# Pooling ahead of the projection, and unsplit weights, in the second layer of a two-layer backbone kernel

## What was changed

Pooling moves ahead of the projection: `(m - ug)` of the projection is the projection of `(m - x)` of the normed input without shift, for all 1024 input channels. The edit:

- Layer 1's tiles leave `weight_tiles()` for `late_tiles()`, are loaded in pairs (1 MB, `load_late`) into `w_two`, and go to PE as plain fp32 with no halves. ACT and POOL convert no late tile, and DVE has no share of `w_lo`.
- `xn` is `x1` times gain and root, with no shift (`xn_set`). ACT copies each block's own 128 columns with the shift added to `own`, for z.
- `box` sums size after size, each from the sums of the size before: one addition across, one down, edge copies, the product with 1/count, the subtraction of `xn` into `pm[g % 2]`. Sizes go 2, 4, 8, 16, now over 8 blocks of input channels per size.
- z, u and pool are computed with channels on partitions and 128 own tokens as columns: `LATE_STEPS` sets the order. u needs `pm`, pool needs ACT's copy `um` of u, and wd uses the gated `y2` straight as weights; the turns are gone. `pool_scale` comes as 16 columns of `vec` and not as a broadcast of 1 MB.
- SP loads the first five pairs between the projection tiles of layer 0 from the tenth tile on, with `cmask` and `inv` ahead of them, and the next four once those tiles' slots are free.
- Nothing ahead of layer 0's output projection changes.

The core of the diff:

```diff
+LATE_STEPS = (("z", 0), ("z", 1), ("u", 0), ("z", 2), ("u", 1), ("pool", 0), ("z", 3), ("u", 2), ("pool", 1), ("wd", 0), ("u", 3),
+              ("pool", 2), ("wd", 1), ("pool", 3), ("wd", 2), ("wd", 3))
...
+            def load_late(i):
+                s = LATE_SLOT[i]
+                if i >= RING_LATE:
+                    wait_late(sp, i - RING_LATE)
+                elif s < RING:
+                    wait_used(sp, TILES[len(TILES) - RING_LATE + i])
+                sp.dma_start(w_two[s][:], tiles[len(TILES) + 2 * i:len(TILES) + 2 * i + 2].rearrange("t p d -> p t d")
+                             ).then_inc(w_landed[s], 16)
...
+            for b in range(first, len(TILES)):
                 load(TILES[b])
                 if b >= first + 4 and more < len(ada_later):
                     ada_next(more)
                     more += 1
+                if b == first + 5:
+                    RP.wait(sp, ("za", KB - 1))
+                    sp.wait_ge(y_done, HEADS)
+                    sp.dma_start(cmask[:], cmask_in.partition_broadcast(P)).then_inc(c_cm, 16)
+                    sp.dma_start(inv[:], inv_in.rearrange("g n -> (g n)").partition_broadcast(P)).then_inc(c_cm, 16)
+                    sp.wait_ge(y_low, KB)
+                if b >= first + 5 and late < RING_LATE - RING:
+                    load_late(late)
+                    late += 1
...
+            for i in range(late, RING_LATE):
+                load_late(i)
             RE.read(sp, ("wo", KB - 1))
             sp.wait_ge(more_used, len(ada_later))
             sp.dma_start(g1_bc[:], ada_b1.partition_broadcast(P)).then_inc(c_b1, 16)
-            sp.dma_start(p_scale[:], scale_in.partition_broadcast(P)).then_inc(c_last, 16)
             sp.dma_start(f_g[:], fg_in.partition_broadcast(P)).then_inc(c_last, 16)
+            for i in range(RING_LATE, LATE_PAIRS):
+                load_late(i)
...
+                if n in ("z", "u"):
+                    dst = RE.take(pe, (n, g))
+                    if n == "u":
+                        pe.wait_ge(pm_done, g + 1)
+                    src = own if n == "z" else pm[g % 2]
+                    for m in range(4):
+                        if m % 2 == 0:
+                            two = late_pair()
+                        for k in range(KB):
+                            if (n, g, m) == ("z", 0, 0):
+                                pe.wait_ge(own_done, k + 1)
+                            ins = pe.matmul(dst[:, m * P:(m + 1) * P], two[:, m % 2, k * P:(k + 1) * P], src[:, k, :],
+                                            start=(k == 0), stop=(k == KB - 1))
...
+                    two = late_pair()
+                    for m in range(4):
+                        for k in range(4):
+                            c = slice(k % 2 * 512 + m * P, k % 2 * 512 + (m + 1) * P)
+                            ins = pe.matmul(dst[:, m * P:(m + 1) * P], two[:, k // 2, c], um[g % 2][:, k, :],
+                                            start=(k == 0), stop=(k == 3))
...
+                        ins = pe.matmul(ps[3][:, half, :], y2[g % 2][:, m, :], src[:, m % 2, half * 512:half * 512 + 512],
+                                        start=(g == 0 and m == 0), stop=(last and m == 3))
...
-            highs_to(LATE + RING - 1)
...
             for k in range(KB):
+                dve.scalar_tensor_tensor(xn[:, k, :], x1[:, k, :], gain[:, 2, k:k + 1], rs1[:], ALU.mult, ALU.mult)
+                dve.drain().then_inc(xn_set, 1)
+
+            def box(g, src, first, rows, width):
+                w = WINDOWS[g]
+                half, wide = w // 2, width - w // 2
+                lo, hi = (-1, 0) if w == 2 else (-w // 4, w // 4)
...
+                dve.tensor_tensor(across, src[:, :, 0:wide], src[:, :, half:half + wide], ALU.add)
+                dve.drain()
...
+                dve.tensor_tensor(rows_of(at_v(a, b)), rows_of(at_h(a + lo, b + lo)), rows_of(at_h(a + hi, b + hi)), ALU.add)
+                if to_first < a:
+                    dve.tensor_copy(rows_of(at_v(to_first, a - 1)), rows_of(at_h(to_first + hi, a - 1 + hi)))
+                if to_last > b:
+                    dve.tensor_copy(rows_of(at_v(b + 1, to_last)), rows_of(at_h(b + 1 + lo, to_last + lo)))
+                dve.drain()
+                if g >= 2:
+                    RE.wait(dve, ("u", g - 2))
...
+                dve.tensor_tensor(grid, at_v(0, GRID_H - 1)[:, :, :, c:c + OWN_W], share, ALU.mult)
+                dve.drain()
+                dve.tensor_tensor(grid, grid, of_own(xn), ALU.subtract)
+                dve.drain().then_inc(pm_done, 1)
...
+            level = box(0, *level)
             dve.wait_ge(c_b1, 16)
             for half in range(2):
...
+            for g in range(1, GROUPS):
+                level = box(g, *level)
+            def gated(g):
+                RE.read(dve, ("z", g))
+                dst = RE.wait(dve, ("pool", g))
...
+                    dve.scalar_tensor_tensor(y2[g % 2][:, m, :], dst[:, m * P:(m + 1) * P], vec[:, i:i + 1],
+                                                   z1[:, g, m, :], ALU.mult, ALU.mult)
+                dve.drain().then_inc(RE.out(("pool", g)), 1)
```

More of the change, by code:

```diff
@@ L487, in wait_used, with wait_late @@
                 RE.wait(eng, t[:2])
+        def wait_late(eng, i):
+            n, j = LATE[2 * i][0:2]
+            if n == "pool":
+                RE.wait(eng, (n, j))
+            elif n != "wd" and j % 4:
+                RE.wait(eng, (n, j // 4))
+            else:
+                eng.wait_ge(late_used, sum(1 for t in LATE[:2 * i + 1:2] if t[0] == "wd" or t[0] != "pool" and t[1] % 4 == 0))
         def low_part(eng, b):
@@ L743, in _ @@
             more += 2
-            for b in range(first, LATE):
+            late = 0
+            for b in range(first, len(TILES)):
                 load(TILES[b])
@@ L786, in low_to @@
                 for b in range(low_next[0], TI[t] + 1):
[L787 to L788 removed]
+                    low_part(pool, b)
                 low_next[0] = TI[t] + 1
@@ L1264, in _ @@
                 else:
-                    RE.read(pe, ("turn", g))
-                    if at_n == 0:
+                    RE.read(pe, ("pool", g))
+                    if g == 0:
                         pe.wait_ge(x1_std, 1)
-                    last = at_n == GROUPS - 1
+                    last = g == GROUPS - 1
+                    pairs = [late_pair() for _ in range(2)] if last else []
                     steps = [(m, half) for half in range(2) for m in range(4)] if last else [
@@ new lines, in _ @@
+                act.wait_ge(xn_set, k + 1)
+                act.activation(own[:, k, :].rearrange("p (r c) -> p r c", c=OWN_W), of_own(xn)[:, k], ACT.Identity,
+                               bias=mod[:, SHIFT1, k:k + 1]).then_inc(own_done, 1)
+            for n, g in LATE_STEPS:
+                if n == "z":
+                    dst = RE.wait(act, (n, g))
+                    act.activation(z1[:, g].rearrange("p m t -> p (m t)"), dst, ACT.Silu).then_inc(RE.out((n, g)), 1)
+                elif n == "u":
+                    dst = RE.wait(act, (n, g))
+                    if g >= 2:
+                        RE.wait(act, ("pool", g - 2))
+                    act.activation(flat(um[g % 2][:]), dst, ACT.Copy).then_inc(RE.out((n, g)), 1)
@@ L2267, in _ @@
+            for g in range(GROUPS):
+                gated(g)
+            dve.wait_ge(c_last, 16)
             dve.drain()
```

397 lines of the change are left out of this document (88 added, 309 removed).

## What the kernel has to compute

```python
hx = _rmsnorm(x, norm_g[1]) * (1 + scale_x) + shift_x
p = hx @ win_odd                                  # (1024, 4096)
u, z = p[..., :2048], p[..., 2048:]
for g, w in enumerate((2, 4, 8, 16)):             # 4 groups of 512 channels
    ug = u[..., g * 512:(g + 1) * 512]
    m = box_mean over w grid rows, then over w grid columns, of ug
    y_g = (m - ug) @ pool_w[g]
y = concat(y_g) * pool_scale * silu(z)
x = x + gate_x * (y @ wout_odd)
return _rmsnorm(x, final_g)
```

## The kernel as it stood

| | us |
|---|---|
| three timed runs | 1049.55, 1048.30, 1048.82 (median 1048.82) |
| span of the profiled execution, slowest core | 1046.3 |
| spans of the eight cores in it | 1035.5 to 1046.3 |
| PE, DVE, POOL, ACT busy in it | 905.0, 622.8, 395.5, 378.8 |
| output projection of layer 0 begins, ends | 801.6, 871 |
| first matmul of layer 1, last one | 883.6, 1037.8 |

### Its profile

The page is one execution under the profiler, slowest core; times in us unless marked ns, Lnnn a source line. Parts: engine busy times, 40 slices in busy tenths (PEclk is TensorE's granted clock), DMA queues, the critical chain, the costliest instruction groups (busy, mean ns, idle before and its releaser), DMA issues.

```text
span 1046.3 us, 14096 instructions; the slowest of 8 cores (1035.5 to 1046.3 us)
## 1 busy us (share of the span) xinstructions
PE 905.0 (86%) x4970; PEld 782.2 (75%) x4970; DVE 622.8 (60%) x699; ACT 378.8 (36%) x487; POOL 395.5 (38%) x222
## 2 busy tenths in 40 slices
PE   3662999999899999999999998988978996975875
PEld 2321689998798999999996775856946995965654
DVE  4421755552594415351246678776887666799986
ACT  7501443331213343221354271351550433643443
POOL 3300241221002133330656237264163475765454
PEclk9875769999999999999999998999989998988888
DMA  7354712222501223314651141241333575545552
GB/s 246 113 151 119 239 44 72 65 70 96 161 2 61 84 72 94 82 41 138 208 175 51 33 149 61 81 131 51 101 118 137 154 228 201 197 154 171 165 211 109
DMA packets 44844, 126.54 MB, mean 121 GB/s; under 512 B 12184, under 2 KB 16152, under 8 KB 44392
## 3 DMA queue, kind: packets, MB, share of 16 engines
q1 hardware_dynamic: 35880, 120.86, 35.8%
q10 hardware_dynamic: 8896, 4.78, 1.7%
HBM read 115.80 MB, written 9.83 MB: 120 GB/s over the span
## 4 chain that ended last, share of the span: by engine, by line
PE 50%; DVE 21%; DVEq 7%; DMA 6%; ACT 5%; issue 5%; SPq 4%; POOL 1%; ACTq 1%; POOLq 0%
PE ps L853 14%; PE ps L854 14%; PE ps L855 14%; SPq L597 3%; DVE acc L1677 2%; PE ps L1131 2%; DVE w_lo L493 2%; DMA st_scratch<-st 2%; DVEq L2009 2%; SPq L605 2%; PE ps L942 2%; DVE p_buf L2008 2%; DMA ada<-in_ada_w 1%; DVEq L2171 1%; ACT w_hi L1290 1%
## 5 line engine op out<-in xcount | busy, mean ns | idle before, releaser
L493 POOL TENSOR_TENSOR w_lo<-w_raw,w_hi 128x1024 fp32r<-128x1024 f32 x107 | 276.6, 2594 | 404.7 <-ACT w_hi L1290 400.5
L1290 ACT ACTIVATE w_hi<-w_raw 128x1024 fp32r<-128x1024 f32 x129 | 134.9, 1056 | 91.2 <-PE ps L855 57.3
L853 PE MATMUL ps<-h_hi,w_hi 128*128 128x512 f32 (+4 forms) x344 | 116.2, 338 | 7.2 <-POOL h_lo L844 6.8
L854 PE MATMUL ps<-h_lo,w_hi 128*128 128x512 f32 (+4 forms) x344 | 115.8, 337 | 0.0
L855 PE MATMUL ps<-h_hi,w_lo 128*128 128x512 f32 (+4 forms) x344 | 115.6, 336 | 0.0
L1131 PE MATMUL ps<-p_buf,v_tok 128*128 128x368 f32 (+7 forms) x320 | 79.9, 397 | 26.7 <-DVEq L2084 26.3
L1131 PEld LDWEIGHTS ps<-p_buf,v_tok 128*128 128x128 f32 x320 | 55.7, 200 | 56.8 <-issue 42.2
L853 PE MATMUL ps<-w_hi,h_hi 128*128 128x256 f32 x320 | 91.5, 286 | 0.0
L855 PE MATMUL ps<-w_hi,h_lo 128*128 128x256 f32 x320 | 91.1, 285 | 0.0
L854 PE MATMUL ps<-w_lo,h_hi 128*128 128x256 f32 x320 | 91.1, 285 | 0.0
L853 PE MATMUL ps<-hw,w_hi 128*128 128x368 f32 (+1 forms) x256 | 88.5, 346 | 0.6 <-issue 0.3
(11 more groups left out here) (306 smaller groups left out, 1973.4 us busy)
## 6 DMA issues: line engine op xcount, KB each, us to landing
w_raw<-in_tiles SPq DMA_DIRECT2D x129, 512.0 KB, 4.4
ada<-in_ada_w SPq DMA_DIRECT2D x32, 512.0 KB, 4.3
ada_buf<-in_ada_w SPq DMA_DIRECT2D x16, 512.0 KB, 16.6
x_raw<-in_x_tok SPq DMA_DIRECT2D x8, 512.0 KB, 12.3
hw<-hw_scratch SPq DMA_DIRECT2D x2, 1600.0 KB, 8.0
st_scratch<-st SPq DMA_DIRECT2D x16, 184.0 KB
v_raw<-st_scratch SPq DMA_DIRECT2D x5, 512.0 KB, 7.3
win_raw<-in_win_tok SPq DMA_DIRECT2D x4, 400.0 KB
```

The costliest lines, as they stand in the source:

```text
L493: return eng.tensor_tensor(w_lo[s][:], w_raw[s][:], w_hi[s][:].bitcast(F32), ALU.subtract).then_inc(w_low[BY_DVE[b]], 1)
L853: pe.matmul(dst, ah, bh, start=start, stop=False)
L854: pe.matmul(dst, ah, bl, start=False, stop=False)
L1290: act.activation(w_hi[SLOT[n]][:], w_raw[SLOT[n]][:], ACT.Copy).then_inc(w_high, 1)
```

## On the chip

The edit saved 3.8% of the run time.

The change makes the kernel faster: 1007.68 and 1008.59 us in the two executions that were not disturbed, against 1048.3 to 1049.55 before. The ratio is 0.962, with a 95% interval of 0.959 to 0.965. The forecast was 998.3, so it fell some 10 us too low, and its range of 987 to 1013 holds the result. In some executions of any version some cores, of one half of the chip or of both, ran at a lower granted clock than the others; they are left out of the ratios, and where a profile has such cores, the text says which cores it is read on.

A forecast was written before the change was run, and what follows sets the result against it. The old end was taken as set by splitting and DVE's box sums, with PE at lower clock after stands. Dense end 978.6 + clock 2.5 + tail 8.45 + backlog 6.2 = 995.8 us span; 998.3 timed, range 987 to 1013.

The forecast's parts named there:

- Price of plain fp32: Late matmuls: a plain fp32 call costs 0.218 us at 128 columns and 0.858 us at 512, together 97.3 us.
- rival (a): Late plain fp32 matmuls: weight loads queue instead of staying hidden, +68.5 us, 1067 us, slower; chance 0.05.
- Path to the first late matmul: Norm behind the projection: conversion goes (-0.95 us), mask product shrinks (-2.0 us), first z tile done at 883.1 us.
- Dense stage: Late matmuls: 68.0 us narrow plus 27.5 us of wd, ending at 978.6 us, with PE never waiting for box sums.
- Rival (d): Transfer queue is the bound at 250 GB/s: projection stands 19 us, dense stage +7, total 1018 us; chance 0.07.
- Clock: Start of the late stage: lower granted clock after PE's idle gap costs 2.5 us, between nothing and 4.
- (b): Late stage: clock stays patchy because PE still starves in places, 14 us more, 1012 us; chance 0.08.
- (c): Every core's array is slowed below 2.4 GHz under eight dense cores, +20 us, 1018 us; chance 0.03.
- Transfers: Layer 0's output projection: five early pairs leave a queue backlog, so PE stands +6.2 us, between 0 and 11.
- bad end: Whole kernel: all terms at their bad end (+5, +1.5, +3 for `pm` or gating) give 1008 us.
- Tail: After the last matmul: 8.45 us, unchanged by the edit.

The follow-up runs named there:

- pairs_timed: Changed kernel with the five early pair transfers of late weights issued only behind the projection's loop; 993.89 us in its fastest execution, the others 1004.96 to 1075.97.

## Review

### Why the prediction held, and where it missed

- **Price of plain fp32, and rival (a).** 0.218 us a call of 128 columns was forecast, 0.223 measured; 0.858 of 512 columns, 0.859 measured. Over 320 calls the difference makes 1.6 us. Weight loads stay hidden, which the z products made twice also show: rival (a), 1067 us, is out. It was rightly given little, and the rule beside it, that of the Trainium skill, "TensorE: Matmul & The Clock Gate", Part 3, does not describe these records.
- **Path to the first late matmul.** The mask product took 0.54 us as forecast. From the projection's last matmul to the last `own` the way is 0.8 us longer than forecast, mostly in the drains of `xn` (0.12 us apart, not 0.07).
- **Dense stage.** From there to the last matmul: 99.0 us against 98.0 forecast, clock term included. The means were ready 5.6, 9.6, 19 and 25 us ahead of their u, against some 3, 7, 17 and 25 in the forecast, and tripling the additions made just the first two late. The transfers (282 GB/s at a share of 0.84) never held it up. Rival (d) had the right cause and put most of its cost in the right place: its 19 us for the projection lie nearer to what came than the forecast's 6. But its rate (250 GB/s) was too low, and it expected 7 us in the dense stage, where there is none.
- **Clock, and rivals (b) and (c).** On the chip of the forecast the stage is at 1.00 from 902 on, so neither came about. 2.5 us for the clock was twice too much. Rival (c) is the subtle one: it was dismissed by rows of one chip, and on the last chip used dense matmuls were slowed, not behind a granted clock of 1.00 as the rival had it, but at a granted clock of 0.81 for part of the time. That cost 9 us of late stage there, not 20. The Trainium skill, "TensorE: Matmul & The Clock Gate", Part 1, has dense matmuls on three cores of a die bring 13/16 of the clock: 13/16 is 0.8125, and the last chip agrees. The first chip does not, with eight dense cores at 1.00.
- **Transfers: the step that failed.** The term was +6.2 us, with bounds of 0 and 11; it measured +14.9, outside its own bounds. The mechanism was right (backlog, three tiles of slack, PE waiting for POOL's low halves behind late tiles), the size was not, for three reasons. `cmask` and `inv` were named and then entered no sum: the window from 838 to 842.5 shows 122 GB/s at a share of 0.95, and moving them takes 4.0 us off the projection. The ceiling was taken as 359 GB/s from a stretch at a share of 0.91; the saturated queue gave (341 x 9.5 + 289 x 11 + 361 x 13) / 33.5 = 332 GB/s, and 11.1 MB at 359 instead would have taken 2.5 us less. And a stand has a price behind itself: after the first one the clock was 0.77 for 11 us, up to 2.5 us of work. If they simply added, these would be 9.0 us for the 8.7 missed; but they overlap, since PE waits for the queue again behind the slow stretch, and no run gives the split. Core 5 kept a clock of 1.00 throughout, and its projection took 81.1 us against 84.4 on core 0: by this pair of cores the queue alone costs some 12 us, and the clock about 3 at most. The forecast put the clock's cost only where PE already used to idle.
- **What kept the total in the range.** The forecast's own bad end was 1008, and the result lies on it. That it holds is luck in part: the one large term overran its bounds, and the others came within 1 us of their middle instead of adding to it. In the dense stage two misses even cancel in part: 1.6 us more for the calls, some 1.3 less for the clock.
- **Tail** 8.5 us, as forecast. Sum of the misses: 8.7 + 0.8 + 1.0 is 10.5, of which the profiled span shows 10.3 (1006.1 against 995.8).

### What to carry to other kernels

Before a prefetch is slipped between transfers that something waits for, add up what the queue must carry in that stretch at the rate of a saturated stretch, packets included, and ask whether the prefetch is needed at all: here PE idled for 8 us right behind, time enough for what the first products read. When low halves are made by a second engine, price the engines that splitting keeps busy too, since a silent GpSimd spared VectorE 1.3 to 1.7 us on products, additions and copies alike, which is more than two thirds of a short one. And an all-core kernel whose matmuls become dense should be timed on more than one chip.

### What the runs showed of the hardware beyond that

- The granted clock has a state at 0.81 beside the two levels. It is not that of a whole half of the chip: in pairs_timed core 4 was at 0.81 from 826 to 877 us while core 6, of the same half, was at 1.00 over nearly the same time. Core 4, then core 6:

```profile
826.00:877.00 51.00, 51.00 (x272) 51.00 (x272) 28.34 (x22) 12.81 (x17) 25.36 (x10) 0.81 0.76 241
```

```profile
826.00:865.00 39.00, 39.00 (x234) 39.00 (x233) 24.23 (x19) 10.27 (x13) 20.28 (x8) 1.00 0.89 302
```

- On the last chip the kernel before lost 0.4% against the first (1053.2 against 1048.8), while the version with the late pairs lost 1.6% against its one time at the higher clock (1010.0 against 993.9). The kernel with the dense late stage paid more there than the one with gaps. Whether the density brings the clock on is not shown.
- Between 805 and 895 us the transfers of SP's queue land in the order in which they were issued: a tile of 512 KB that lands within 3.6 us at the least took up to 18.4 us, with three pairs, two other tiles and two modulation blocks still under way when it was issued.
